# Stick-breaking scores: the own block's mask from TensorE to GpSimd, and two reorderings around the norm

## The edit

Four things are edited. The four matmuls of the token sums move from before the last input slice of the forget gates into it, behind the first four matmuls of head 0. `own_norm` for `rtok` moves on VectorE ahead of the splits of two weight units, and on ScalarE the wait for `rtok` moves behind `turned_keys(0)`. The mask matmul of each head goes. In its place GpSimd multiplies the own block of `sp` by `keep` (1 where allowed, else 0), and multiplies the own block of `sn` by `keep` and adds `drop` (1 - keep); VectorE's scan now waits for the second of these on `sn`, its multiply for the one on `sp`.

```diff
-                if k == 6:
-                    pe.wait_ge(sem["rounded"], 1)
...
-                    mm.then_inc(sem["norm0_pe"], 1)
+            def token_sums():
+                pe.wait_ge(sem["rounded"], 1)
+                pe.wait_ge(sem["sq_hi"], 1)
+                pe.wait_ge(sem["sq_lo"], 1)
+                for n, half in enumerate((SQ_hi, SQ_lo)):
+                    for c in range(2):
+                        mm = pe.matmul(ps[:, 6 + c, :], ones_r[:], half[:, c * HALF:(c + 1) * HALF], start=n == 0, stop=n == 1,
+                                       skip_group_check=True)
+                mm.then_inc(sem["norm0_pe"], 1)
+
             pe.wait_ge(sem["x_hi"], KT)
             pe.wait_ge(sem["x_lo"], KT)
             for h in range(3):
                 for n in range(3):
+                    if h == 0 and n == 2:
+                        token_sums()
                     mm = forget(h, KT - 1, n)
...
-                    pe.wait_ge(sem["rounded"], 3)
...
-                    mm = pe.matmul(ps[:, c, :], qb_lo[:, h, :], Kb[h % 2][:, cols], start=False, stop=(c == 1), skip_group_check=True)
-                    if c == 0:
-                        pe.matmul(ps[:, 0, 0:P], ident_r[:], negm_r[:], start=False, stop=True, skip_group_check=True)
+                    mm = pe.matmul(ps[:, c, :], qb_lo[:, h, :], Kb[h % 2][:, cols], start=False, stop=True, skip_group_check=True)
...
-            dve.wait_ge(sem["ident_in"], 16)
-            dve.tensor_copy(ident_r[:], ident[:]).then_inc(sem["rounded"], 1)
-            dve.wait_ge(sem["negm_in"], 16)
-            dve.tensor_copy(negm_r[:], negm[:]).then_inc(sem["rounded"], 1)
+            dve.wait_ge(sem["keep_in"], 16)
+            dve.tensor_scalar(drop[:], keep[:], -1.0, 1.0, ALU.mult, ALU.add).then_inc(sem["drop_made"], 1)
...
             gate_out(3)
-            decayed_key(0)
-            decayed_key(1)
-            split_lo(U_V + 1)
-            split_lo(U_QB)
-
             def own_norm(to, of, at_, n):
...
+            decayed_key(0)
+            decayed_key(1)
             own_norm(rtok, R, diag, T // P).then_inc(sem["rtok_ready"], 1)
+            split_lo(U_V + 1)
+            split_lo(U_QB)
+
...
-                dve.wait_ge(sem["sn_made"], h + 1)
+                dve.wait_ge(sem["sn_masked"], h + 1)
                 dve.tensor_tensor_scan(n[:, 0:T - 1], n[:, 0:T - 1], ones[:, 0:1].broadcast_to([P, T - 1]), 1.0,
                                        ALU.mult, ALU.mult).then_inc(sem["prod_done"], 1)
                 dve.wait_ge(sem["prod_done"], h + 1)
+                dve.wait_ge(sem["sp_masked"], h + 1)
                 dve.tensor_tensor(s[:, 1:T], s[:, 1:T], n[:, 0:T - 1], ALU.mult).then_inc(sem["a_done"], 1)
...
+        @block.gpsimd
+        def _(pool):
+            pool.wait_ge(sem["keep_in"], 16)
+            pool.wait_ge(sem["drop_made"], 1)
+            for h in range(SB_HEADS):
+
+                pool.wait_ge(sem["sp_made"], h + 1)
+                pool.tensor_tensor(sp[h % 2][:, 0:P], sp[h % 2][:, 0:P], keep[:], ALU.mult).then_inc(sem["sp_masked"], 1)
+                pool.wait_ge(sem["sn_made"], h + 1)
+                pool.tensor_tensor(sn[h % 2][:, 0:P], sn[h % 2][:, 0:P], keep[:], ALU.mult).then_inc(sem["sn_kept"], 1)
+                pool.wait_ge(sem["sn_kept"], h + 1)
+                pool.tensor_tensor(sn[h % 2][:, 0:P], sn[h % 2][:, 0:P], drop[:], ALU.add).then_inc(sem["sn_masked"], 1)
+
...
             act.preload_act_table_set(LOG_EXP)
+            turned_keys(0)
             act.wait_ge(sem["rtok_ready"], 1)
-            turned_keys(0)
             sb_values(0)
```

More of the change, by code:

```diff
@@ L43 @@
 EPS = 1e-6
-NEG = -1e30
 TINY = 2.0 ** -64
@@ L117 @@
 V_ALL = 48
-C_IDENT, C_NEGM, C_MASK = 0, 128, 256
+C_IDENT, C_KEEP, C_MASK = 0, 128, 256
 C_ALL = C_MASK + LEVELS * P
@@ L123 @@
 SEMS = """
-vec_in ident_in negm_in mask_in xa0_in xa1_in x0_in x1_in x2_in x3_in x4_in x5_in f0_in f1_in f2_in f3_in f4_in f5_in
+vec_in ident_in keep_in mask_in xa0_in xa1_in x0_in x1_in x2_in x3_in x4_in x5_in f0_in f1_in f2_in f3_in f4_in f5_in
 raw0_in raw1_in raw2_in raw3_in raw4_in raw5_in raw6_in raw7_in raw8_in raw9_in raw10_in xown_in gfin_in
@@ L131 @@
 m_hi m_lo m_sq m_sum_pe rm_ready rmem_ready
-kn_made kb_hi kb_ready z_pe sp_made sn_made prod_done a_done aT_pe aT_evac av_pe ybT_hi ybT_lo km_left
+kn_made kb_hi kb_ready z_pe sp_made sn_made sn_kept drop_made sp_masked sn_masked prod_done a_done aT_pe aT_evac av_pe ybT_hi ybT_lo km_left
 merged mT_pe mT_hi mT_lo x1_made x1T_pe x1T_hi x1T_lo ssq_made sum_made r_norm
@@ L144, in constants @@
     c[:, C_IDENT:C_IDENT + P] = s == t
-    c[:, C_NEGM:C_NEGM + P] = NEG * (t <= s)
+    c[:, C_KEEP:C_KEEP + P] = t > s
     for lev in range(LEVELS):
@@ L202, in build @@
         qb_hi, qb_lo = at("qb_hi", 202, [P, SB_HEADS, P], F32R), at("qb_lo", 207, [P, SB_HEADS, P], F32R)
-        ident_r, negm_r = at("ident_r", 206, [P, P], F32R), at("negm_r", 206.5, [P, P], F32R)
+        drop = at("drop", 206.5, [P, P])
         yaT_hi, yaT_lo = at("yaT_hi", 184, [P, 4, P], F32R), at("yaT_lo", 186, [P, 4, P], F32R)
@@ L230, in build @@
         hT_lo = [at(f"hT_lo{i}", 150 + i, [P, 2, P], F32R) for i in range(2)]
-        ident, ones, negm = (at(n, 192 + 0.5 * i, [P, P]) for i, n in enumerate(("ident", "ones", "negm")))
+        ident, ones, keep = (at(n, 192 + 0.5 * i, [P, P]) for i, n in enumerate(("ident", "ones", "keep")))
         vec = at("vec", 193.5, [P, V_ALL])
@@ L1480, in _ @@
             split_hi(U_V)
-            for name, c0, dst, w in (("ident_in", C_IDENT, ident[:], P), ("negm_in", C_NEGM, negm[:], P),
+            for name, c0, dst, w in (("ident_in", C_IDENT, ident[:], P), ("keep_in", C_KEEP, keep[:], P),
                                      ("mask_in", C_MASK, mask[:].rearrange("p a b -> p (a b)"), LEVELS * P)):
```

## The computation

```python
def rms_norm(x, gain):
    y = xf * lax.rsqrt(jnp.mean(xf * xf, axis=-1, keepdims=True) + EPS)
    return y * gain

# stick-breaking, one block of 128 queries, 8 heads of 64, 1024 keys
z = jnp.einsum('bhqd,bhkd->bhqk', q_blk, kh) * scale
causal = key_pos[None, :] < q_pos[:, None]
log_rest = jnp.where(causal, jax.nn.log_sigmoid(-z), 0.0)
between = lax.cumsum(log_rest, axis=3, reverse=True) - log_rest
log_a = jax.nn.log_sigmoid(z) + between
a = jnp.where(causal, jnp.exp(log_a), 0.0)
return jnp.einsum('bhqk,bhkd->bhqd', a, vh)
```

## Where the time went without the edit

| | |
|---|---|
| median of 3 runs | 466.83 us (466.73 to 466.95) |
| profiled execution, time of its own | 468.21 us |
| its span on the slowest core (core 4) | 466.4 us; the cores 463.6 to 466.4 us |
| granted TensorE clock of the cores | 0.996 to 0.999 |
| TensorE matmul busy | 455.2 us (98%) |
| VectorE, ScalarE busy | 336.6 us (72%), 291.0 us (62%) |
| GpSimd busy | 0.2 us, 4 instructions |
| chain that ended last, share of TensorE | 81% |

### Profiler output for the unedited kernel

One profiled execution on the slowest core, in us unless ns is written; L12 is line 12 of the kernel. 1 busy time (PEld: TensorE's weight loads), 2 busy tenths in 40 slices (PEclk: granted clock), 3 DMA queues, 4 the chain that ended last, 5 costly groups with the idle time before them and its releaser, 6 DMA issues.

```text
span 466.4 us, 5970 instructions; the slowest of 8 cores (463.6 to 466.4 us)
## 1 busy us (share of the span) xinstructions
PE 455.2 (98%) x2338; PEld 380.2 (82%) x2338; DVE 336.6 (72%) x337; ACT 291.0 (62%) x314; POOL 0.2 (0%) x4
## 2 busy tenths in 40 slices
PE   7899999999999999999999999999999999999995
PEld 3787878888888888888888999888888788888884
DVE  3698987540597886763635789798955799998973
ACT  3878665152655638553535887777655888777654
POOL 0000000000000000000000000000000000000000
PEclk9999999999999999999999999999999999999999
DMA  8926041222042050424226999999995779999921
GB/s 216 326 91 229 4 129 61 82 103 79 11 170 90 1 180 18 164 96 177 90 91 201 311 332 344 344 339 330 341 337 195 264 203 324 339 344 341 339 94 46
DMA packets 14684, 90.66 MB, mean 194 GB/s; under 512 B 1728, under 2 KB 2240, under 8 KB 4672
## 3 DMA queue, kind: packets, MB, share of 16 engines
q1 hardware_dynamic: 13648, 88.35, 56.3%
q10 hardware_dynamic: 1008, 1.93, 1.3%
HBM read 89.74 MB, written 0.52 MB: 194 GB/s over the span
## 4 chain that ended last, share of the span: by engine, by line
PE 81%; DVE 7%; DMA 4%; ACT 3%; issue 2%; SPq 1%; ACTq 0%; DVEq 0%
PE ps L380 51%; PE ps L367 13%; PE ps L855 6%; DMA x_raw<-first 4%; PE ps L560 2%; PE ps L673 1%; PE ps L609 1%; PE ps L549 1%; DVE SQ L928 1%; PE ps L393 1%; DVE sn L1069 1%; DVE W_lo L899 1%; PE ps L535 1%; PE ps L799 1%; PE ps L780 1%
## 5 line engine op out<-in xcount | busy, mean ns | idle before, releaser
L899 DVE TENSOR_TENSOR W_lo<-raw,W_hi 128x2048 fp32r<-128x2048 f32 x77 | 174.8, 2287 | 48.8 <-ACT W_hi L1408 48.7
L1408 ACT ACTIVATE W_hi<-raw 128x2048 fp32r<-128x2048 f32 x77 | 146.5, 1916 | 42.2 <-PE ps L380 29.5
L380 PE MATMUL ps<-W_hi,X_hi 128*128 128x512 f32 x172 | 68.8, 400 | 0.0
L380 PE MATMUL ps<-W_hi,X_lo 128*128 128x512 f32 x172 | 67.2, 391 | 0.0
L380 PE MATMUL ps<-W_lo,X_hi 128*128 128x512 f32 x172 | 67.0, 389 | 0.0
L380 PEld LDWEIGHTS ps<-W_hi,X_lo 128*128 128x128 f32 x172 | 32.3, 188 | 7.1
L380 PEld LDWEIGHTS ps<-W_lo,X_hi 128*128 128x128 f32 x172 | 32.4, 188 | 6.3
L380 PEld LDWEIGHTS ps<-W_hi,X_hi 128*128 128x128 f32 x172 | 32.3, 188 | 6.3 <-issue 0.2
L380 PE MATMUL ps<-W_hi,x2T_hi 128*128 128x512 f32 x88 | 35.2, 400 | 0.0
L380 PE MATMUL ps<-W_hi,x2T_lo 128*128 128x512 f32 x88 | 34.5, 392 | 0.0
L380 PE MATMUL ps<-W_lo,x2T_hi 128*128 128x512 f32 x88 | 34.3, 390 | 0.0
(11 more groups left out here) (255 smaller groups left out, 876.0 us busy)
## 6 DMA issues: line engine op xcount, KB each, us to landing
raw<-weights SPq DMA_DIRECT2D x78, 1024.0 KB, 12.0
x_raw<-first SPq DMA_DIRECT2D x2, 1024.0 KB, 17.2
x_raw<-first SPq DMA_DIRECT2D x4, 256.0 KB, 7.9
x_raw<-first SPq DMA_DIRECT2D x2, 512.0 KB, 11.6
F_raw<-first SPq DMA_DIRECT2D x1, 576.0 KB, 16.6
X<-x_own ACTq DMA_DIRECT2D x1, 512.0 KB, 9.7
gfin<-g_final_rows ACTq DMA_DIRECT2D x1, 512.0 KB, 9.7
F_raw<-first SPq DMA_DIRECT2D x1, 448.0 KB, 20.0
```

The lines of the kernel that those rows point to most:

```text
L380: mm = pe.matmul(bank, a(kx + k), w, start=(first and k == 0 and n == 0), stop=(last and k == 3 and n == 2), skip_group_check=True)
L899: dve.tensor_tensor(W_lo[s][:], raw[RAW_SLOT[u]][:], W_hi[s][:].bitcast(F32), ALU.subtract).then_inc(sem["w_lo"], 1)
L1408: return act.activation(dst, src, func, **kw)
```

## Forecast, written ahead of the run

TensorE was taken to bound the kernel: 0.96 us from the mask matmul plus waits of 0.3 and 0.2 us, together about 1.5, less 0.3 to 0.5 us new waiting, net 1.0 to 1.1: 465.8 us, range 465.0 to 467.1.

## Timing with the edit

The edit cost 0.89% of the run time.

| | before | after |
|---|---|---|
| median of 5 runs | 466.73 us (466.01 to 466.95) | 470.27 us (470.16 to 472.07) |
| profiled span, slowest core | 466.4 us (core 4) | 470.1 us (core 5) |
| spans of the cores | 463.6 to 466.4 us | 465.4 to 470.1 us |
| granted clock of the cores | 0.996 to 0.999 | 0.992 to 0.999 |
| GpSimd busy, instructions | 0.2 us, 4 | 23.4 us, 28 |

The ratio is 1.0089, 95% interval 1.0078 to 1.0101: slower by 3.5 us, where 465.8 us, 1.0 to 1.1 us less, was forecast.

What follows compares the result with a forecast made beforehand.

Steps and rivals of the forecast that it cites:

- the mask matmul: On TensorE, once a head: removing it was to save 0.12 us each, 0.96 us over eight heads.
- two waits that the reorderings remove: On TensorE: 0.3 us for the norms behind the turned keys and 0.2 us for the squares' remainder were to go.
- the norms come later: Behind the moved token sums: reciprocal norms come about 0.7 us later, which nothing close behind them needs.
- GpSimd's chain: Between sigmoid and scan: two operations on `sn` with handovers take 1.0 to 1.2 us, estimated without any GpSimd row.
- The prediction's way to the other side: GpSimd operations about 1 us each, scan 2.7 us later, TensorE waits 2.0 us at head 6: 467.8 us; slower, chance 0.12.
- the delay comes once, at head 6: At heads 6 and 7: 0.3 to 0.5 us of new TensorE waiting, once, as head 7 moves along with head 6.
- The slack of 0.7 us: At head 6: VectorE's multiply ends at 189.93, TensorE's transposes start at 190.64 us.
- no wait at the values of heads 2 and 3: No term for this place; later stages were said to have no such waits and simply to start earlier.

## Afterwards

### Why the prediction was wrong

The forecast was 465.8 us, 1.0 to 1.1 us less; the kernel became 3.5 us slower, 470.27 us, outside the range of 465.0 to 467.1 us.

**The main cause.** VectorE's scan of each stick-breaking head now waits for two chained GpSimd operations, and TensorE, which takes the transposes in a fixed order, waits for VectorE. In one stage of the kernel (last forget-gate matmul to last values matmul) the time went 145.7 us before, 145.2 with the reorderings alone, 144.2 with no mask anywhere, 144.9 with GpSimd doing the same 24 operations on a tile nobody waits for, 146.1 with the scan waiting for one of them, and 148.2 or 149.5 us, by core, with the scan waiting for both. Waiting costs 3.3 us at full clock (148.2 - 144.9) and 4.6 us with the clock loss (149.5 - 144.9); GpSimd at work with nobody waiting costs 0.7 us.

**Right: what is taken away, the second half in part by luck.** The prediction priced the mask matmul at 0.12 us a head, 0.96 us in all; taking it away measured 1.0 us. It gave 0.5 us to two waits that the reorderings remove, 0.3 us at the turned keys and 0.2 us at the token sums; with the reorderings alone the stage became 0.5 us shorter. But the token sums lie ahead of the stage. The whole 0.5 us belongs to the wait shown as 0.3 us: on the one core of the kernel before that didn't have it, the stage already took 145.2 us. The move of the sums did end the wait for the squares' remainder, 0.2 to 0.9 us on six cores before, on all but one core; what that gives in time, no run here shows by itself. That the norms come later disturbed nothing.

**Wrong: the price of GpSimd's chain.** The prediction took 1.0 to 1.2 us from sigmoid to scan for both operations and their handovers, whatever VectorE does. With VectorE idle, at head 0, that is what they take: two times 0.46 us, from 126.16 to 127.16 us. But a GpSimd operation that starts while VectorE works on two inputs in SBUF ends only 0.25 to 0.35 us after VectorE's: 2.05 us at head 6 behind a weight split, 2.44 us at head 1 behind a scan. From the end of head 6's `sn` sigmoid (186.04 us) to the scan (188.74 us) it was 2.7 us. For 1.8 us of them VectorE was itself still in the weight splits; the last 0.9 us it waited for GpSimd. The prediction's way to the other side had the same 2.7 us and a wait of 2.0 us, and slower was given only 0.12; nothing in the trace of before stood against it, since no GpSimd work ran there. That its 2.7 us came out is luck, as it went by operations of about 1 us each, where 2.05 and 0.46 us were measured, and left out VectorE's own lateness. The Trainium skill, page "SBUF — State Buffer", section "Who interferes with whom", says that a VectorE instruction with two SBUF inputs contends with a GpSimd instruction that reads SBUF. The same section of the Trainium skill says that the order of issue decides who blocks whom. The traces agree with both: 0.46 us for the addition during `kn<-ps,R`, which has one input in PSUM, against 2.32 us for it during a scan that began first; where GpSimd was first, it was the scan that took up to 0.27 us longer.

**Wrong: that the delay comes once, at head 6.** The prediction said that for most heads VectorE comes to the scan later than GpSimd's masks are done, and priced head 6 alone. In the trace of before VectorE already waited for ScalarE's sigmoid ahead of two scans, 1.0 us at head 4 and 0.2 us at head 5, so there any GpSimd time is added in full:

```profile
DVE sn L1069 <- ACT sn L1408: 1.3, 2, 1.0
```

In the changed kernel it waited for GpSimd before five of the eight scans, 5.0 us in all, of it 2.0 and 0.9 us at heads 4 and 5. What that added it carried along: counted from the start of that stage, its two weight splits ahead of head 6 began 1.3 us later than before. They held up GpSimd at head 6, and GpSimd held up the scan. VectorE's multiply of head 6 then ended 2.9 us later than before, at 192.59 - 53.8 against 189.93 - 54.0 us: 1.3 us from earlier heads, 1.0 us because at head 6 the scan had to wait behind the splits, and 0.6 us because splits, scan and multiply took longer beside GpSimd. The slack of 0.7 us was rightly read; the delay against it was 2.9 and not 1.0 to 1.2 us. With one operation less on `sn` the splits ended 0.8 us behind head 6's sigmoid and not 1.8 us, and TensorE's wait there fell from 2.4 to 0.9 us.

**Wrong: no wait at the values of heads 2 and 3.** The prediction put nothing for this place, where TensorE's matmuls had no wait before. In the trace of before, the chain that ended last leaves TensorE just there: from the turned queries over VectorE's scans and multiplies, the key norm and ScalarE's copies back to TensorE at 161.49 us, with nothing to spare: TensorE's weight loads already waited 0.5 us for those copies, though its matmuls did not.

```profile
147.04 0.60 PE ps L393 x4
...
150.59 1.23 DVE sp L1072
151.82 2.21 DVE sn L1069
...
155.19 1.23 DVE kn L1056
...
160.43 1.01 ACT aT L1408
...
161.49 0.54 PE ps L560 x5
```

```profile
PEld ps L560 <- ACT aT L1408: 0.5, 1, 0.5
```

Even without any mask 0.2 us of waiting appeared there, 0.6 us with GpSimd beside, and 1.3 us in the changed kernel, where the second of these scans waits 0.90 us for GpSimd.

**Missed: the clock.** After the 2.4 us wait, TensorE's granted clock averaged 0.68 over the next 5.4 us on core 5: its matmuls ran at 0.63 us each for a while, the lower of the levels 1.2 and 2.4 GHz, then at 0.39 to 0.40 us again. The 12 matmuls of the gate unit took 4.19 instead of 2.77 us. Six of the eight cores show this (stage 149.5 to 149.6 us), two do not (148.2 us), and the slowest core sets the time; so the clock is some 1.3 to 1.4 us of the measured loss. Why two cores were spared after the same wait, no run here shows.

The sum, at the stage of core 5: 144.2 us without any mask, of which 0.2 us is a wait at the values of heads 2 and 3, + 1.1 (that wait grown to 1.3) + 2.4 (head 6) + 1.4 (clock) = 149.1 us, where 149.5 were measured. The 0.4 us left over has no place in the rows; it isn't the clock, as the cores at full clock leave 0.5 us over (144.2 + 1.1 + 2.4 = 147.7, measured 148.2).

### What to carry to other kernels

Before a step of a chain is moved to GpSimd, see what VectorE does at that moment: here a short GpSimd operation that started next to a long VectorE operation with two inputs in SBUF lasted as long as that one, and VectorE then waited for it in turn. "No wait" in a table of waits isn't slack: look in the chain for the places where it leaves TensorE and comes back just in time, and look where the engine that will have to wait is already waiting today. Carry a delay of an in-order engine over all that follows on it. A new TensorE wait can cost more than itself: behind the 2.4 us wait here the clock fell on six of eight cores.

### What the runs showed of the hardware

- A GpSimd multiply or addition of 128x128 float32 took 0.46 us when VectorE was idle or read only one operand in SBUF (0.54 us for the first in a kernel). During a VectorE operation with two SBUF inputs it ended 0.25 to 0.35 us behind that operation; the longest took 2.51 us.
- The reverse was small: a scan that found a GpSimd operation running or pending took 2.44 to 2.55 us instead of 2.28 us, a multiply mostly 1.30 (once 1.44) instead of 1.23 us.
- A wait of 2.4 us in a TensorE that was otherwise busy was followed by some 3.5 us of matmuls at 0.63 instead of 0.39 us on six of eight cores; a wait of 0.9 us at the same place on none.
